# Weights of an encoder block stored tile by tile, 16 KB per partition in one run

**Profiler page.** How to read it: one execution, slowest core, us unless ns; L and a number is a source line. 1 busy time by engine, 2 the same in 40 slices (tenths; PEclk the granted TensorE clock), 3 DMA queues, 4 the chain that set the end, 5 groups by cost and what they waited for, 6 DMA issues and landing times.

```text
span 1206.8 us, 18545 instructions; the slowest of 8 cores (1194.0 to 1206.8 us)
## 1 busy us (share of the span) xinstructions
PE 1119.6 (93%) x6512; PEld 583.6 (48%) x6512; DVE 663.5 (55%) x1114; ACT 409.8 (34%) x755; POOL 177.7 (15%) x143
## 2 busy tenths in 40 slices
PE   2499999899999999957999999999999989999995
PEld 1366776344445677623444444444444434444442
DVE  6233767736643276675588758776035842220557
ACT  3222345624442234634355544446000033430000
POOL 3001011021100000143221112120060000002400
PEclk9999999999999999988999999999999999999998
DMA  9999686987556754395657697567876299455512
GB/s 215 153 172 173 96 119 86 210 182 105 70 71 91 113 80 60 40 178 105 90 111 135 110 162 116 121 105 131 196 92 89 96 215 160 72 82 82 80 52 88
DMA packets 151778, 141.91 MB, mean 118 GB/s; under 512 B 37860, under 2 KB 140516, under 8 KB 151432
## 3 DMA queue, kind: packets, MB, share of 16 engines
q0 software_dynamic: 104144, 86.65, 53.8%
q1 hardware_dynamic: 47544, 54.07, 16.6%
HBM read 202.04 MB, written 16.78 MB: 181 GB/s over the span
## 4 chain that ended last, share of the span: by engine, by line
PE 80%; DMA 8%; DVE 6%; ACT 2%; issue 2%; SPq 1%; POOL 0%; DVEq 0%; another core or an unknown queue 0%; ACTq 0%; POOLq 0%
PE bank L308 49%; PE bank L524 15%; PE bank L417 9%; DMA wada<-w_ada 4%; PE bank L375 3%; DMA wb<-w_up 3%; DVE cbuf L936 2%; DMA u<-nb 2%; ACT nb L689 1%; PE bank L303 1%; DVE x1r L1048 1%; SPq L1317 1%; PE bank L397 1%; PE bank L334 1%; PE bank L362 1%
## 5 line engine op out<-in xcount | busy, mean ns | idle before, releaser
L308 PE MATMUL bank<-hT,wb 128*128 128x512 bf16 (+4 forms) x2304 | 419.3, 336 | 28.7 <-DVE sg L1003 14.7
L308 PEld LDWEIGHTS bank<-hT,wb 128*128 128x128 bf16 x2304 | 224.2, 98 | 197.0 <-issue 37.0
L308 PE MATMUL bank<-h2T,wb 128*128 128x512 bf16 x1024 | 228.7, 384 | 5.5 <-DMA wb<-w_up 5.5
L524 PE MATMUL bank<-wb,fT 128*128 128x512 bf16 x1024 | 221.3, 379 | 1.2 <-ACT rr L777 1.2
L659 ACT ACTIVATE sg<-bank,pvec 128x512 f32<-128x512 f32 (+4 forms) x182 | 110.3, 608 | 196.6 <-PE bank L308 186.5
L308 PEld LDWEIGHTS bank<-h2T,wb 128*128 128x128 bf16 x1024 | 100.8, 99 | 128.2 <-issue 12.4
L524 PEld LDWEIGHTS bank<-wb,fT 128*128 128x128 bf16 x1024 | 100.2, 98 | 122.2 <-issue 1.7
L1079 DVE TENSOR_TENSOR fT<-rr 128x512 bf16<-128x512 bf16 x128 | 63.1, 507 | 116.6 <-ACT rr L777 116.2
L777 ACT ACTIVATE rr<-bank,pvec 128x512 bf16<-128x512 f32 x128 | 85.9, 685 | 120.7 <-PE bank L308 118.3
L619 ACT ACTIVATE slot<-slot,eps 128x1 f32<-128x1 f32 (+1 forms) x65 | 18.0, 294 | 258.6 <-DVE slot L1099 233.2
L1091 DVE TENSOR_TENSOR gt<-bank,g2b 128x512 f32<-128x512 f32 x32 | 21.7, 680 | 108.1 <-PE bank L524 108.1
(11 more groups left out here) (103 smaller groups left out, 1059.7 us busy)
## 6 DMA issues: line engine op xcount, KB each, us to landing
wb<-w_in POOLq DMA_DIRECT2D x18, 1024.0 KB, 15.1
wb<-w_up POOLq DMA_DIRECT2D x16, 1024.0 KB, 13.6
wb<-w_down POOLq DMA_DIRECT2D x16, 1024.0 KB, 9.9
wada<-w_ada POOLq DMA_DIRECT2D x12, 1024.0 KB, 22.1
wb<-w_in POOLq DMA_DIRECT2D x20, 512.0 KB, 11.1
xt<-xs SPq DMA_DIRECT2D x16, 512.0 KB, 11.6
x<-xs SPq DMA_DIRECT2D x16, 512.0 KB, 7.7
x1d<-x SPq DMA_DIRECT2D x16, 512.0 KB, 4.9
```

Source lines behind the costliest of these rows:

```text
L308: i = pe.matmul(out, lhs(kc), rhs(kc), start=(kc == 0), stop=(kc == KC - 1))
L524: i = pe.matmul(bank[t], fT[:, fc, t * 128:(t + 1) * 128], wb[w % NWB][:, kc, :], start=(fc == 0), stop=(fc == FC - 1))
```

**Starting point.**

| | us |
|---|---|
| median of 3 runs | 1327.5 |
| lowest, highest | 1212.46, 1376.3 |
| the profiled execution's own time | 1207.84 |
| its span (slowest core) | 1206.8 |
| TensorE (PE) busy in it | 1119.6 (93%) |
| VectorE busy | 663.5 (55%) |
| ScalarE busy | 409.8 (34%) |
| GpSimd busy | 177.7 (15%) |
| DMA engines, share taken by GpSimd's queue | 53.8% |
| DMA engines, share taken by SyncE's queue | 16.6% |

**Reference program.**

```python
mod = silu(c) @ w_ada + b_ada                      # 1024 -> 6 x 1024
shift1, scale1, gate1, shift2, scale2, gate2 = split(mod, 6)
h = layernorm(x) * (1 + scale1) + shift1
z = h @ w_in + b_in                                # 1024 -> 7 x 1024
a_val, a_gate, b_gb, b_gc, b_x, g_a, g_b = split(z)
u = causal_depthwise_conv(a_val * sigmoid(a_gate), conv_a_w) + conv_a_b   # width 31
y_a = silu(layernorm(u, ln_a_g, ln_a_b)) @ w_a_out + b_a_out
y_b = (b_gb * causal_depthwise_conv(b_gc * b_x, conv_b_w)) @ w_b_out      # width 3
merged = sigmoid(g_a) * y_a + sigmoid(g_b) * y_b
x = layernorm(ALPHA * x + (1 + gate1) * (merged @ w_o + b_o), ln1_g, ln1_b)
h = layernorm(x) * (1 + scale2) + shift2
f = square(relu(h @ w_up + b_up))                  # 1024 -> 4096
x = layernorm(ALPHA * x + (1 + gate2) * (f @ w_down + b_down), ln2_g, ln2_b)
```

**Change tried.** The host cuts every weight matrix into the tiles that the kernel loads, in the order of the buffer: for each partition its 8 row groups of 512 values, one behind the other. In DRAM a partition's 4096 float32 of a tile are then one run of 16 KB, where they were 8 pieces of 2 KB, a row of the matrix apart. The tiles loaded as two halves of 256 columns get tensors of their own, in which a partition's 2048 values of a half are one run of 8 KB, where they were 8 pieces of 1 KB; in the buffer such a half still lies as 8 pieces. The order of the loads, the buffers, the waits and all arithmetic stay.

```diff
-    w_ada = din("w_ada", [D, 6 * D])
-    w_in = din("w_in", [D, 7 * D])
...
+    w_ada = din("w_ada", [12, 128, 4096])
+    w_g = din("w_g", [4, 128, 4096])
+    w_g0 = din("w_g0", [4, 128, 2048])
+    w_x = din("w_x", [4, 128, 4096])
+    w_gb = din("w_gb", [2, 128, 4096])
+    w_m = din("w_m", [8, 2, 128, 2048])
+    w_o = din("w_o", [2, 128, 4096])
+    w_up = din("w_up", [8, 128, 4096])
+    w_down = din("w_down", [8, 128, 4096])
...
-        def wsrc(w, r0, c0, n=512):
-            return w.rearrange("(kc p) c -> p kc c", p=128)[:, r0 // 128:r0 // 128 + 8, c0:c0 + n]
+        def flat(t):
+            return t.rearrange("p a b -> p (a b)")
...
-            pool.dma_start(out=wada[nt], in_=wsrc(w_ada, 0, nt * 512)).then_inc(*s_.step(nt, 16))
-
-        def whole(i, w, r0, c0):
+            pool.dma_start(out=flat(wada[nt]), in_=w_ada[nt]).then_inc(*s_.step(nt, 16))
+
+        def whole(i, src):
...
-            pool.dma_start(out=wb[i % NWB], in_=wsrc(w, r0, c0)).then_inc(*d_wa[i % NWB].step(i, 16))
+            pool.dma_start(out=flat(wb[i % NWB]), in_=src).then_inc(*d_wa[i % NWB].step(i, 16))
...
-            pool.dma_start(out=wb[i % NWB][:, :, 0:256], in_=wsrc(w, 0, c0, 256)).then_inc(*d_wa[i % NWB].step(i, 16))
+            pool.dma_start(out=wb[i % NWB][:, :, 0:256], in_=src).then_inc(*d_wa[i % NWB].step(i, 16))
...
+    def tiles(w, places, n=512):
+        w3 = f(w)
+        return np.stack([w3[r0:r0 + D, c0:c0 + n].reshape(KC, 128, n).transpose(1, 0, 2).reshape(128, KC * n) for r0, c0 in places])
```

More of the change, by code:

```diff
@@ L1158, in ada, with first_half, other_half @@
             s_ = d_ada[nt if nt < 4 else 4 + nt % 2]
-            pool.dma_start(out=wada[nt], in_=wsrc(w_ada, 0, nt * 512)).then_inc(*s_.step(nt, 16))
-        def whole(i, w, r0, c0):
+            pool.dma_start(out=flat(wada[nt]), in_=w_ada[nt]).then_inc(*s_.step(nt, 16))
+        def whole(i, src):
             if i >= NWB:
                 G.wait_ge(*wfree[i - NWB][0].at(wfree[i - NWB][1]))
-            pool.dma_start(out=wb[i % NWB], in_=wsrc(w, r0, c0)).then_inc(*d_wa[i % NWB].step(i, 16))
-        def first_half(i, w, c0):
+            pool.dma_start(out=flat(wb[i % NWB]), in_=src).then_inc(*d_wa[i % NWB].step(i, 16))
+        def first_half(i, src):
             if i >= NWB:
                 G.wait_ge(*wfree[i - NWB][0].at(wfree[i - NWB][1]))
-            pool.dma_start(out=wb[i % NWB][:, :, 0:256], in_=wsrc(w, 0, c0, 256)).then_inc(*d_wa[i % NWB].step(i, 16))
-        def other_half(i, w, c0):
-            pool.dma_start(out=wb[i % NWB][:, :, 256:512], in_=wsrc(w, 0, c0, 256)).then_inc(*d_wb[i % NWB].step(i, 16))
+            pool.dma_start(out=wb[i % NWB][:, :, 0:256], in_=src).then_inc(*d_wa[i % NWB].step(i, 16))
+        def other_half(i, src):
+            pool.dma_start(out=wb[i % NWB][:, :, 256:512], in_=src).then_inc(*d_wb[i % NWB].step(i, 16))
         def merge_w(b, n):
-            i, g = WM[b] + n, n // 2
-            first_half(i, w_in, (6144 if n % 2 == 0 else 5120) + g * 256)
-            other_half(i, w_b_out if n % 2 == 0 else w_a_out, g * 256)
+            first_half(WM[b] + n, w_m[n, 0])
+            other_half(WM[b] + n, w_m[n, 1])
         def up_w(b, g):
-            whole(WU[b] + g, w_up, 0, g * 512)
+            whole(WU[b] + g, w_up[g])
         def down_w(b, n):
-            whole(WD[b] + n, w_down, (n % 4) * 1024, (n // 4) * 512)
+            whole(WD[b] + n, w_down[n])
         def bias(b, t):
@@ L1196, in front @@
             if b == 1:
[L1197 to L1202, removed]
+                for n in range(4):
+                    whole(WG[1] + n, w_g[n])
+            whole(WX[b], w_x[0])
+            whole(WX[b] + 1, w_x[1])
             if b == 0:
@@ L1205, in front @@
                 ada(7)
-            whole(WX[b] + 2, w_in, 0, 4608)
-            whole(WX[b] + 3, w_in, 0, 3584)
+            whole(WX[b] + 2, w_x[2])
+            whole(WX[b] + 3, w_x[3])
             if b == 0:
@@ L1210, in front @@
                 ada(9)
-            whole(WGB[b], w_in, 0, 2048)
-            whole(WGB[b] + 1, w_in, 0, 2560)
+            whole(WGB[b], w_gb[0])
+            whole(WGB[b] + 1, w_gb[1])
         pool.memset(identf, 1.0).then_inc(*g_id.step(0))
@@ L1219, in pool_program @@
             ada(nt)
[L1220 to L1225, removed]
+        first_half(0, w_g0[0])
+        first_half(1, w_g0[1])
+        other_half(0, w_g0[2])
+        other_half(1, w_g0[3])
+        whole(2, w_g[2])
+        whole(3, w_g[3])
         ada(4)
@@ L1245, in pool_program @@
         G.wait_ge(*a_nb.at((1, 3)))
-        pool.dma_start(out=wo[0], in_=wsrc(w_o, 0, 0)).then_inc(*d_wo[0].step(0, 16))
+        pool.dma_start(out=flat(wo[0]), in_=w_o[0]).then_inc(*d_wo[0].step(0, 16))
         G.wait_ge(*a_nb.at((1, 7)))
-        pool.dma_start(out=wo[1], in_=wsrc(w_o, 0, 512)).then_inc(*d_wo[1].step(0, 16))
+        pool.dma_start(out=flat(wo[1]), in_=w_o[1]).then_inc(*d_wo[1].step(0, 16))
         merge_w(1, 2)
@@ L1468 @@
     bcm = np.ascontiguousarray(np.broadcast_to(bcv[None, :], (128, 6 * D)))
-    wts = dict(w_ada=f(w_ada).reshape(D, 6 * D), w_in=f(w_in).reshape(D, 7 * D), w_a_out=f(w_a_out).reshape(D, D),
-               w_b_out=f(w_b_out).reshape(D, D), w_o=f(w_o).reshape(D, D), w_up=f(w_up).reshape(D, DFF),
-               w_down=f(w_down).reshape(DFF, D))
+    def tiles(w, places, n=512):
+        w3 = f(w)
+        return np.stack([w3[r0:r0 + D, c0:c0 + n].reshape(KC, 128, n).transpose(1, 0, 2).reshape(128, KC * n) for r0, c0 in places])
+    wi = f(w_in).reshape(D, 7 * D)
+    wao, wbo = f(w_a_out).reshape(D, D), f(w_b_out).reshape(D, D)
+    wm = []
+    for g in range(4):
+        for gate, out in ((6144, wbo), (5120, wao)):
+            wm.append(np.stack([tiles(wi, [(0, gate + g * 256)], 256)[0], tiles(out, [(0, g * 256)], 256)[0]]))
+    wts = dict(w_ada=tiles(f(w_ada).reshape(D, 6 * D), [(0, 512 * n) for n in range(12)]),
+               w_g=tiles(wi, [(0, c_) for c_ in (1024, 0, 1536, 512)]),
+               w_g0=tiles(wi, [(0, c_) for c_ in (1024, 0, 1280, 256)], 256),
+               w_x=tiles(wi, [(0, c_) for c_ in (4096, 3072, 4608, 3584)]),
+               w_gb=tiles(wi, [(0, c_) for c_ in (2048, 2560)]),
+               w_m=np.stack(wm),
+               w_o=tiles(f(w_o).reshape(D, D), [(0, 0), (0, 512)]),
+               w_up=tiles(f(w_up).reshape(D, DFF), [(0, 512 * n) for n in range(8)]),
+               w_down=tiles(f(w_down).reshape(DFF, D), [((n % 4) * 1024, (n // 4) * 512) for n in range(8)]))
     in_maps = []
```

**Effect.** The edit cost 0.63% of the run time.

| | before | after |
|---|---|---|
| median, us (11 runs each) | 1213.38 | 1217.85 |
| lowest, us | 1208.96 | 1214.79 |
| span of the profiled execution (slowest core) | 1206.8 | 1216.8 |
| spans of the other cores | from 1194.0 | from 1204.5 |

The ratio of after to before is 1.0063, 95% interval 1.0049 to 1.0077: slower by about 7.6 us, where 6 us faster was forecast. On either kernel some executions are disturbed and much longer (two of the first three of before were, which made their median 1327.5 us), and the ratio leaves them out.

A forecast was written before the change was run, and what follows sets the result against it. The prediction took TensorE to bound the kernel. Gains of 4 us in the early stretch and 3 us before w_up, less 1 us for small copies, took 1208 us to 1202 us; range 1188 to 1330 us.

The forecast's parts named there:

- TensorE bounds the kernel, and only waits for weights can be given back: Whole kernel: TensorE busy 1119.6 of 1206.8 us; only the part of the remaining 87 us waiting for weights can return.
- A tenth off the early stretch, 4 us gained: Kernel start, 43.55 us while the first conditioning tiles land: long runs save perhaps a tenth of packet cost, 4 us.
- Half of the 5.5 us before w_up, 3 us gained: TensorE's 5.5 us wait for w_up: about half of it goes, 3 us gained.
- 1 us for small copies behind longer weight packets: Loss set against the gains: small copies held behind longer weight packets cost 1 us.
- the strongest way to the other side: Convolution result copies (11.77 and 10.27 us on the chain) and x rows at the start get fewer turns on each engine.
- The price of the other side, 1240 us, if copies and rows took three times as long: Same copies and starting x rows taking three times as long: kernel ends near 1240 us; slower by over 2% given 0.09.

**Why the prediction was wrong.**

**Main cause.** The change made a weight packet hold a DMA engine about seven times as long (0.77 us for 8 KB written, 0.11 us for 1 KB), and the two DMA queues share an engine packet by packet. So SyncE's queue lost its share of the engines wherever long weight packets were in flight. At the start the x rows come through that queue: between 5 and 24 us it moved 1.19 MB where it had moved 3.89 MB, the last x packet started at 48.9 instead of 26.7 us, and the projection stood 12 us behind. The second loss is at the second block: with a tile of w_o in flight the copies of the convolution's result landed after 18.95 instead of 10.27 us on the slowest core. With only the first four conditioning tiles put back to short packets the ratio to the kernel before fell from 1.0063 to 0.997; with only those four tiles long and all else as in the kernel before it was 1.0064. These four transfers alone carry a loss as large as the measured one.

**TensorE bounds the kernel, and only waits for weights can be given back.** Its busy time held (1119.6 and 1116.9 us). The second half failed: it took the change to act on waits for weights, and counted only 1 us for waits on other transfers. The wait of the transposes for normalized x went from 12.4 to 20.5 us.

**A tenth off the early stretch, 4 us gained.** The estimate of the packets' cost was on the low side: the weight queue took 45.1% of the engines instead of 53.8%, a sixth less, and the last packet of the four conditioning tiles started at 40.1 instead of 47.8 us. The step from there to a gain failed. The stretch ends when tiles and rows are both there. The last row packet had started 21 us before the last tile packet, and the change used up more than all of this slack. The chain of waits of before showed only the tiles, since it shows only what came last.

**Half of the 5.5 us before w_up, 3 us gained.** Right in sign, too small: the slowest core after was 10.3 us quicker there than the slowest core before (from the end of the first block's MLP to the end of the kernel 246.6 us before, 236.3 us after). The whole wait of 5.5 us went. The likely reason is the same turns, here to the weights' advantage: a tile of w_up landed after 10.0 instead of 13.6 us, a reload of x1 after 20.8 instead of 14.3. The new place in DRAM has a part in it too, as said below. The other half is TensorE's clock. The kernel before, core 5, with what TensorE did in each stretch (us; busy us and count of TensorE, its weight loads, VectorE, ScalarE, GpSimd; granted clock; DMA share; GB/s):

```profile
983.00:995.00 12.00, 8.64 (x41) 3.72 (x38) 2.55 (x6) 4.12 (x6) 0.87 (x1) 0.95 1.03 256
995.00:1012.00 17.00, 16.81 (x66) 7.13 (x67) 2.98 (x7) 4.81 (x7) 0.00 (x0) 0.83 1.08 187
```

and after, core 2, a stretch of the same length in the same stage:

```profile
1015.00:1032.00 17.00, 17.00 (x80) 7.73 (x79) 4.25 (x10) 6.87 (x10) 0.53 (x1) 1.00 1.00 245
```

After the wait of 3.5 us that ended at 995 us the granted clock was 0.83 over 17 us, and 66 matmuls went through where 80 did without the wait. In shorter stretches it was 0.50 (the lower level, 1.2 GHz) from 995 to 998 us, 0.55 to 1001 us and 1.00 from there. After the wait of 2.0 us that ended at 976 us it was 0.60 over 4 us. The 512 matmuls on w_up's tiles kept TensorE busy for 115.4 us before and 110.7 after, so the clock cost 4.7 us beside the 5.5 us of waits. That is not so on every core: core 2 of the kernel before waited 5.0 us for w_up, 2.8 us at the longest, and its matmuls took 379 ns in the mean, as without a wait.

**1 us for small copies behind longer weight packets.** This is the term that failed in size, and the one that turned the sign. The mechanism was the one named as the strongest way to the other side. In the sum it stood at 1 us for the small copies, though nothing in the rows bounded it there, and the x rows at the start had no term at all. It cost 12 us at the start, on the x rows, and 8.7 us on the slowest core at the copies of the convolution's result in the second block, where a tile of w_o is in flight: in 7 us the copies moved 0.03 MB where they had moved 0.25. With the w_o tiles short as well as the first four, every core's copy took 10 to 11 us and the ratio fell from 0.997 to 0.9917. In the kernel after three of eight cores had 17 to 19 us and the others 10 to 11: on the three, w_o's packets started 9 to 10 us before the copies had landed, on the others at most 1.8 us before.

**The price of the other side, 1240 us, if copies and rows took three times as long.** For the x tiles at the start the factor was near: their median landing went from 13.5 to 37.3 us, 2.8 times. For the copies it was not: the second block's went from 10.27 to 18.95 us on the slowest core, and the median of all 64 from 8.4 to 7.9. Most copies meet short packets, since the merge tiles keep packets of 512 bytes; in 9 us of the first block they moved 0.52 MB before and 0.53 MB after. That, and the 10 us given back at w_up, is why the time was too high.

**The account.** Three steps, each a pair of kernels: short packets for the first four tiles are worth 0.93% (1.0063 to 0.997), short packets for w_o 0.53% more (0.997 to 0.9917), and what is left of the change gains 0.83% against the kernel before. The last was seen at w_up, and most of it comes with short packets too. With every whole tile in the new place but in short packets the ratio was 0.9943 (0.9924 to 0.9962), not 1, and w_up was waited for 1.2 to 2.0 us where it had been up to 5.5. Making 58 of the 64 tiles long, all but the first four and w_o, took the last of that wait away and gave 0.9917 (0.9901 to 0.9933). The two intervals overlap and the chips differ, so a gain in time from long packets isn't shown. Whether the place or the gap of 256 bytes between the pieces brings the 0.57% stays open.

**What to carry to other kernels.**

When a change lengthens the packets of one DMA queue, list what travels in the other queues in the same stretches: each of their packets may wait for one of the long ones, and here small copies and first loads suffered. Short packets were clearly better in six tiles of 64, beside the first loads and beside the small copies; in the other 58 long packets did no harm, and a gain from them isn't shown. The length can be chosen tile by tile. A load that lands well ahead of its use has a slack that the chain of waits doesn't show: find it before changing what it shares the engines with.

**What the runs showed of the hardware.**

- The two queues got equal counts of packets in two pairs of sizes: 1059 to 1055 with 1 KB against 256 bytes, 146 to 146 with 8 KB against 256 bytes, each in 7 us.
- Length saves little per byte. A converting packet took 0.114 us in the mean for 1 KB written, 0.397 for 4 KB and 0.771 for 8 KB, so per KB 0.114, 0.099 and 0.096 us. The median of the 8 KB packets was 0.625 us.
- Two waits of TensorE for w_up on core 5, 2.0 and 3.5 us long, were followed by a granted clock of 0.60 over 4 us and of 0.50 to 0.55 over 6 us, then 1.00 again. This cost 4.7 us beside the 5.5 us of waits.
